# Latent products ahead of the last transposes, row splits inside the last attention units, constants ahead of a small load

## What was changed

Four edits. The latent products of tiles 0 and 1 are issued between the transposes of tile 2 and of tile 3, that of tile 2 behind the transposes of tile 3, and the job order is changed to ck0, ck1, ck2, ki, ck3. ScalarE copies the index keys after three of the four squares. The high halves of the attention rows of tiles 0 and 1 are made inside the loop, behind units 6 and 7, after all logits are done, and the high halves of the second half of the output weights after both. On GpSimd the load of `a_b_s` is issued after the constants instead of before them.

```diff
--- before.py
+++ after.py
@@ -86,8 +86,9 @@
         jobs.add("dve", "sp", g)
     for l in range(DEPTH):
         if l == 1:
-            jobs.add("act", "ki")
             for i in range(NT):
+                if i == NT - 1:
+                    jobs.add("act", "ki")
                 jobs.add("dve", "ck", i)
             for b in range(4):
                 jobs.add("act", "qi", b)
@@ -565,7 +566,6 @@
 
             g = nc.gpsimd
             last_tok, last_row = pool.to_reg(T - 1), pool.to_reg(2 * T - 1)
-            pool.dma_start(BS, a_b_s[0].rearrange("g t -> t g"), allow_slow_non_contiguous=True).then_inc(bs_loaded, 16)
             link(g.memset(ident[:], 0.0))
             link(g.affine_select(out=ident[:], in_=ident[:], compare_op=ALU.not_equal, fill=1.0, base=0,
                                  pattern=[[-1, P]], channel_multiplier=1))
@@ -578,6 +578,7 @@
             link(g.iota(val[:], pattern=[[T, 2], [P, NT]], base=-NONE, channel_multiplier=1,
                         allow_small_or_imprecise_dtypes=True))
             g.sem_inc(consts_ready, 1)
+            pool.dma_start(BS, a_b_s[0].rearrange("g t -> t g"), allow_slow_non_contiguous=True).then_inc(bs_loaded, 16)
 
             def load_ln(gain, bias):
                 for dst, src in ((LNG, gain), (LNB, bias)):
@@ -792,8 +793,9 @@
                 if l == 1:
                     act.dma_start(KVG, b_kv_g[0].partition_broadcast(P)).then_inc(kvg_loaded, 16)
                     weights_high("b", 1, 1)
-                    copy_job(KIT, "ki")
                     for i in range(NT):
+                        if i == NT - 1:
+                            copy_job(KIT, "ki")
                         job = jobs["ck", i]
                         src = take(job)
                         s.activation(JUNK[:, i, :], src[:, IH:IH + LAT], ACT.Square, accum_out=ss[:, i:i + 1]).then_inc(sq_ready, 1)
@@ -830,6 +832,11 @@
                             s.activation(probs, probs, ACT.Exp, bias=nmx[:, u % 2, j:j + 1],
                                          accum_out=rs[:, u % 2, j:j + 1]).then_inc(p_exp, 1)
 
+                    def first_rows(i):
+                        high, values = row_halves("out", i, 1)
+                        act.wait_ge(job_a, jobs["pv", 2 * i + 1].nth)
+                        s.activation(rounded(high), values, ACT.Copy).then_inc(rows_high, 1)
+
                     s.activation(warm[:], minus_half[:], ACT.Exp)
                     exponentials(0)
                     for u, (qt, hg) in enumerate(UNITS):
@@ -838,12 +845,13 @@
                         for kt in range(1, qt + 1, 2):
                             copy_job(PT[:, kt, :], "tr", u, kt)
                         copy_job(QO[:, 4 * hg:4 * hg + 4, qt * P:(qt + 1) * P], "pv", u)
-                    for i in range(NT):
-                        high, values = row_halves("out", i, 1)
-                        act.wait_ge(job_a, jobs["pv", 2 * i + 1].nth)
-                        s.activation(rounded(high), values, ACT.Copy).then_inc(rows_high, 1)
-                        if i == 0:
-                            weights_high("out", 1, 1)
+                        if u >= len(UNITS) - 2:
+
+                            act.wait_ge(lg_ps, 4 * len(UNITS))
+                            first_rows(u + 2 - len(UNITS))
+                    weights_high("out", 1, 1)
+                    for i in range(2, NT):
+                        first_rows(i)
 
                 act.dma_start(GBB, ple_gb[l].partition_broadcast(P)).then_inc(gbb_loaded, 16)
                 for i in range(NT):
@@ -953,20 +961,17 @@
                     load_router(1)
 
 
-        def attention(pe, open_job, product3, need_xt):
+        def x3(k, i=None):
+
+            cols = slice(0, T) if i is None else slice(i * P, (i + 1) * P)
+            return X3H[:, k, cols], XTv[:, k, cols]
+
+        def attention(pe, open_job, product3, latents):
 
             mm = nc.tensor.matmul
-            for i in range(NT):
-                need_xt("x3a", i)
-            def x3(k, i=None):
-
-                cols = slice(0, T) if i is None else slice(i * P, (i + 1) * P)
-                return X3H[:, k, cols], XTv[:, k, cols]
 
             product3(open_job("ki"), lambda k: halves("b", 1, 0, k, 0, P), x3, ("b", 1, 0)).then_inc(job_done, 1)
-            for i in range(NT):
-                product3(open_job("ck", i)[:, 0:IH + LAT], lambda k: x3(k, i), lambda k: halves("b", 1, 0, k, 2 * ID, MISC_W),
-                         ("b", 1, 0)).then_inc(job_done, 1)
+            latents(NT - 1)
             for b in range(4):
                 product3(open_job("qi", b), lambda k: halves("b", 1, 1, k, b * P, (b + 1) * P), x3,
                          ("b", 1, 1)).then_inc(job_done, 1)
@@ -1091,6 +1096,12 @@
                 pe.wait_ge(tr_v, TR[name, i] + 1)
 
 
+            def latents(i):
+
+                need_xt("x3a", i)
+                product3(open_job("ck", i)[:, 0:IH + LAT], lambda k: x3(k, i), lambda k: halves("b", 1, 0, k, 2 * ID, MISC_W),
+                         ("b", 1, 0)).then_inc(job_done, 1)
+
             pe.wait_ge(consts_ready, 1)
             for i in range(2):
                 pe.wait_ge(x_full[i], 16)
@@ -1124,7 +1135,7 @@
 
             for l in range(DEPTH):
                 if l == 1:
-                    attention(pe, open_job, product3, need_xt)
+                    attention(pe, open_job, product3, latents)
 
 
                 pe.wait_ge(rw_loaded, 64 * (l + 1))
@@ -1323,7 +1334,12 @@
                     if l == 0 and i:
                         next_layer(i - 1)
                 if l == 0:
+
+                    latents(0)
+                    latents(1)
                     next_layer(NT - 1)
+                    latents(2)
+                    need_xt("x3a", NT - 1)
 
 
         def attention_v(dve, v, link, take, weights_low):
```

## The program it belongs to

```python
def dsa_attention(x, w_in, kv_g, w_uk, w_uv, w_out):
    proj = x @ w_in
    q, c_kv, q_idx, k_idx, w_idx = jnp.split(proj, SPLITS_B, axis=-1)
    c_kv = _rms_norm(c_kv, kv_g)                    # 256 latents per token
    score = einsum(relu(q_idx . k_idx), w_idx)      # 8 index heads, causal
    idx = top_k(score, 128)
    probs = softmax(logits of q against the chosen latents)
    o = probs @ c_sel                               # 8 heads of 128
    return o @ w_out

for i in range(2):
    x = LN(ALPHA * x + mix(x))
    x = LN(ALPHA * x + hier_moe(x))
    x = x + (p[i] @ ple_w[i]) * sigmoid(x @ ple_gw[i] + ple_gb[i])
```

## The kernel as it stood

| | before |
|---|---|
| median of the runs | 1139.85 us |
| profiled execution, its own time | 1140.18 us |
| its span | 1138.4 us |
| TensorE busy | 975.3 us (86%) |
| VectorE busy | 459.3 us (40%) |
| ScalarE busy | 318.2 us (28%) |
| GpSimd busy | 237.9 us (21%) |
| chain that ended last | TensorE 60%, DMA 27%, VectorE 8%, ScalarE 2% |

### Its profile

How to read it: one execution, slowest core, us unless ns; L and a number is a source line. 1 busy time by engine, 2 the same in 40 slices (tenths; PEclk the granted TensorE clock), 3 DMA queues, 4 the chain that set the end, 5 groups by cost and what they waited for, 6 DMA issues and landing times.

```text
span 1138.4 us, 14825 instructions
## 1 busy us (share of the span) xinstructions
PE 975.3 (86%) x5700; PEld 655.7 (58%) x5700; DVE 459.3 (40%) x855; ACT 318.2 (28%) x570; POOL 237.9 (21%) x333
## 2 busy tenths in 40 slices
PE   7999983998889788897999988893797978877798
PEld 6886872554444344576868566783553534443376
DVE  3458645111111111874369967646121111111583
ACT  3422211221222122413261354421221212222521
POOL 1011113242323221153000000012342322221135
PEclk9999995998999999898999999996799999999989
DMA  9544029999999997545322300109999999999601
GB/s 348 188 130 171 38 92 382 370 379 401 370 396 385 400 402 302 222 130 197 111 74 75 111 1 1 56 37 366 332 385 388 390 379 390 385 394 399 251 39 55
DMA packets 63003, 282.39 MB, mean 248 GB/s; under 512 B 16096, under 2 KB 19296, under 8 KB 46304
## 3 DMA queue, kind: packets, MB, share of 16 engines
q1 hardware_dynamic: 45200, 254.85, 58.1%
q0 software_dynamic: 11424, 21.00, 5.6%
q10 hardware_dynamic: 6320, 5.71, 1.5%
HBM read 275.23 MB, written 23.07 MB: 262 GB/s over the span
## 4 chain that ended last, share of the span: by engine, by line
PE 60%; DMA 27%; DVE 8%; ACT 2%; issue 2%; POOL 1%; SPq 0%; POOLq 0%; DVEq 0%; ACTq 0%
DMA wa<-in_e_w_in 25%; PE ps L1195 11%; PE ps L1083 9%; PE ps L1084 9%; PE ps L1085 9%; PE ps L1209 5%; PE ps L1062 2%; PE ps L1187 2%; PE ps L1036 2%; PE ps L1069 1%; PE ps L1180 1%; PE ps L978 1%; PE ps L1015 1%; PE ps L1003 1%; PE ps L995 1%
## 5 line engine op out<-in xcount | busy, mean ns | idle before, releaser
L1195 PE MATMUL ps<-wa,XT 128*64 128x256 f32 x1920 | 242.3, 410 | 68.6 <-DMA wa<-in_e_w_in 66.3
L1195 PEld LDWEIGHTS ps<-wa,XT 128*64 128x64 f32 x1920 | 146.9, 148 | 183.9 <-DMA wa<-in_e_w_in 79.5
L1594 DVE TENSOR_TENSOR XT<-XT,ps 128x128 f32<-128x128 f32 x64 | 18.4, 287 | 369.7 <-ACT XT L872 369.7
L1209 PE MATMUL ps<-wb,XT 128*64 128x512 f32 x480 | 115.8, 604 | 0.0
L591 POOL TENSOR_TENSOR scale<-scale,minus_half 128x1 f32<-128x1 f32 x20 | 30.5, 1525 | 368.7 <-DVE scale L1527 368.7
L868 ACT ACTIVATE XT<-ps 128x256 f32<-128x256 f32 x64 | 24.5, 383 | 280.3 <-PE ps L1195 280.3
L1085 PE MATMUL ps<-wb_r,XT_r 128*128 128x512 f32 x256 | 101.6, 397 | 0.0
L1597 DVE COPY B<-ps 64x512 f32<-64x512 f32 x64 | 44.4, 694 | 77.0 <-PE ps L1209 77.0
L1519 DVE TENSOR_TENSOR wa_r<-wa,wb_r 128x1024 fp32r<-128x1024 f32 x56 | 66.2, 1218 | 17.4 <-ACT wb_r L768 17.2
L634 POOL DMA_INDIRECT y_rows<-B,sts x60 | 56.2, 936 | 49.4 <-POOL sts L665 48.4
L878 ACT ACTIVATE B<-ps 64x512 f32<-64x512 f32 x64 | 37.6, 588 | 95.5 <-PE ps L1209 95.5
(11 more groups left out here) (229 smaller groups left out, 1587.9 us busy)
## 6 DMA issues: line engine op xcount, KB each, us to landing
wa<-in_e_w_in SPq DMA_DIRECT2D x60, 2048.0 KB, 27.3
wb<-in_e_w_out SPq DMA_DIRECT2D x60, 1024.0 KB, 22.4
wa<-in_ple_gw SPq DMA_DIRECT2D x4, 2048.0 KB, 18.4
wa<-y_rows SPq DMA_DIRECT2D x8, 1024.0 KB, 12.9
wa<-in_a_w_in SPq DMA_DIRECT2D x3, 2048.0 KB, 19.3
wa<-in_b_w_in SPq DMA_DIRECT2D x3, 2048.0 KB, 8.1
wa<-in_a_w_out SPq DMA_DIRECT2D x2, 2048.0 KB, 8.3
C<-in_e_w_in SPq DMA_DIRECT2D x4, 1024.0 KB, 9.8
```

The source lines that it names most:

```text
L1195: last = mm(ps[n * BLK:(n + 1) * BLK, 2 + k, 0:FF], XGT[k][:, c, :], tile[:, c, n * FF:(n + 1) * FF], start=(c == 0), stop=(c == KD - 1))
L1209: last = mm(ps[n * BLK:(n + 1) * BLK, 4 + 2 * k + n, :], HT[k][:, c, :], tile[:, c, n * BANK:(n + 1) * BANK], start=(c == 0), stop=(c == 1))
```

## Timing with the edit

Run time went down by 0.66%.

The changed kernel took 1133.32 us (median of 7 runs, 1132.21 to 1135.72) against 1140.19 us for the kernel before in the same runs. The ratio is 0.9934 with a 95% interval of 0.992 to 0.9949: 0.66% faster; the medians differ by 6.9 us.

What follows compares the result with a forecast made beforehand. The prediction took the chain of waits to run through TensorE where the change acts. Its gains of 3.8 + 1.9 + 0.2 = 5.9 us gave 1134.0 us, with a range of 1129.5 to 1138.0.

Steps and rivals of the forecast that it cites:

- The wait is filled: Layer boundary: latent products fill TensorE's wait; the last waits 4 to 5 us, clock costs about 2; gain 3.8 us.
- The loads of the router: Layer boundary: router loads start later, so VectorE drains the first latents up to 1.4 us after 542.91.
- The end of attention: Before the output product: the first tile's split on ScalarE and VectorE moves ahead of the last unit's end; gain 1.9 us.
- The start: Kernel start: the second tile of x sets the pace, so moving the small load gives 0.2 us at most.
- Later stages shift as a whole: Later stages: they only move earlier by the summed gains, 5.9 us, with no further term.
- The strongest way to the slower side: Layer boundary, attention: last latent product past 550 at half clock, last unit delayed; 1141.5 us; over 0.5% slower: 0.04.

## Review

### Why the prediction was right, and which terms were off

The forecast was 1134.0 us from a gain of 5.9 us; the kernel took 1133.32, 6.9 us under before. The main cause is that two waits of TensorE were taken out. At the layer boundary its wait was filled with latent products that had stood behind it: from the turn of tile 2 to the end of the latents the kernel before took 28.87 us and the changed one 24.67. And the first attention rows are split before the last unit ends: the output product followed it after 0.66 instead of 3.02 us. With the latents moved alone the kernel was 2.3 us faster (0.9 to 3.6), with the rows alone 3.2 us (1.8 to 4.7), with both and the small load left where it was 6.3 us (3.9 to 8.6). Which of the two is worth more isn't settled.

That the sum came out within 1 us is in part luck. In the two traces the change gained 0.6 us up to the boundary, 4.2 at it and 2.4 at the end of attention; it lost 2.1 us between these, and 2.1 us came behind the routing load, where the traces scatter by 3.4 us. The last two were in no term, and they cancel.

- The wait is filled, the last latent product then waits for a late bank, and the clock falls in that wait: right. Forecast were 4 to 5 us of wait, 2 us for the clock and 3.8 us of gain (9.8 us less 4 and 2, so with the short end of the wait). The trace has 3.70 us of wait and a granted clock of 0.59 over the next 4 us, which is 1.6 us, and 4.2 us of gain. Three traces with the old order took 28.87, 27.48 and 29.11 us for this stretch, three with the new one 24.60 to 24.70, so the gain lies between 2.8 and 4.5 us. With the first latents drained ahead of the query weights the wait was 0.70 us and the stretch 20.16 us, and the kernel took 1129.72 us against 1140.84, a ratio of 0.9896 (0.9873 to 0.992) where the change has 0.9934 (0.992 to 0.9949): the late bank was the price.
- The kept clock by itself is not the gain. With two extra products in the wait, whose results nobody reads, and nothing moved, the clock stayed at 1.00 at the boundary, the last tile was turned as late as in the changed kernel, and the kernel took 1141.69 us against 1140.84.
- The loads of the router would start later and delay the split of the next weights by up to 1.4 us: they started 0.5 us later, but the delay did not come. The load of the router bias occupied its queue for 2.90 instead of 3.97 us, and the low halves ended at 542.40 instead of 542.91. In all five traces in which the wait is filled that load took 2.78 to 2.95 us, in the three others 3.79 to 4.42; why isn't shown.
- The end of attention, 1.9 us: right in the trace, undersized against the median of the runs. With the rows moved alone the wait shrank by 2.36 us and attention up to there grew by 0.44, just 1.9, but the kernel was 3.2 us faster (1.8 to 4.7 by the interval). The term left out what follows the removed wait. In four traces that kept it, of 3.05 to 3.08 us, two went on at full clock and two at half: from the last unit's end to the routing load these took 67.1 instead of 65.5 us; the four without it took 63.1. Averaged, that adds 0.8 us to the 1.9. That this is the rest of the difference is an inference, not shown.
- The start, 0.2 us at most: this step failed. It took the landing of the second tile of x as fixed. With the small load behind the constants the first product started at 10.01 to 10.14 us in three traces; with the load ahead of them it started at 10.78 in the kernel before and at 10.76 to 11.36 in the four others. How much of this reaches the end isn't settled: at the layer boundary tile 2 is turned at 523.9 to 525.6 us with the load behind the constants and at 524.1 to 526.1 with it ahead of them, which overlap. Alone the edit gave a ratio of 0.9986 (0.9972 to 1.0), between nothing and 3.2 us.
- Later stages shift as a whole: this step failed too. From the latents' end to the last unit's end the changed kernel took 166.48 us instead of 164.39. In the first unit TensorE waits 1.1 and 0.9 us in every trace; in the kernel before it goes on at full clock, in the changed one at half (0.57 from 664 to 668 us). Counted as (1 - granted clock) times the time, over this segment the kernel before misses 1.7 us and the changed one 3.4. That is 1.7 us of the 2.1. All four traces with moved latents miss 3.4 us, and so does one of the four others. Whether the move causes it stays open. It fits that the latents moved alone gave only 2.3 us, though their stretch was 4.3 us shorter.

The strongest way to the slower side, a last latent product that starts past 550 us, was not met: it started at 543.84.

### What to carry to other kernels

Work that waits for nothing new belongs in a wait of the engine that sets the time. Then follow its buffers: in a rotation of four banks, products issued early fill the banks early, and their readers have to come earlier too, or a part of the wait returns as a new one (here 3.70 us plus 1.6 us of clock). And price a wait of some 3 us on TensorE with the clock behind it as well, as a chance and not as a certainty.

### What the runs showed of the hardware

The same wait of TensorE, 3.05 to 3.08 us ahead of the output product, was followed by a granted clock of 1.00 in two traces, and in two others by a fall to the lower level, 1.2 GHz (0.62 and 0.57 over the 4 us in which the product starts); after a wait of 3.70 us it fell (0.59 over the next 4 us). This agrees with the Trainium skill, page "TensorE: Matmul & The Clock Gate", section "What's actually happening": the gate's observation runs freely and isn't tied to the kernel's start, so where a burst of matmuls falls in it varies.

Other waits fell out otherwise. Ahead of the transposes of the last unit but one TensorE waits 3.06 or 3.07 us in all eight traces of this study, and the clock fell behind it each time (missing time 1.7 us). In the first unit, behind two waits of 1.1 and 0.9 us, it fell in five traces of eight.

A large load took longer with a small load of another queue in flight. With the load of `a_b_s` issued at 1.47 us, the chain of waits of the kernel before shows 7.41 us for the second tile of x, and with that load at 3.86 us that of the kernel after shows:

```profile
1.70 6.62 DMA X<-in_x
8.37 1.97 PE ps L1067 x8
```

The Trainium skill, page "Trainium Kernel Development and Optimization", section "Key Constraints", says that the loads of all queues run on the same 16 DMA engines and interleave. The traces agree with that: with the small load issued late the large one took 6.62, 6.68 and 6.77 us, with it issued early 7.39 to 8.00 us in five.
